# RWKV stage on eight cores: the delta rule on raw keys, with the inverse squared norms multiplied in where strips and removals leave PSUM

## The chip, the cores and the metric

One Trainium2 chip, all 8 cores, one program. Every core computes its own 256 tokens of a 2048-token prompt and one sample sequence of 4 tokens. The time is that of the slowest core, in device microseconds.

## The reference, cut to what matters

Two layers of a decoder trunk. The even layer mixes tokens with RWKV-7 (8 heads of 64) and with gated linear attention, the odd one with a causal convolution. The change lies in RWKV-7, whose state follows the delta rule along a key of length one:

```python
kk = k * k_k
kk = kk / jnp.maximum(jnp.sqrt(jnp.sum(kk * kk, axis=-1, keepdims=True)), 1e-12)
k = k * (1.0 + (a - 1.0) * k_a)

def _rwkv_step(S, inp):
    r, w, k, v, kk, a = inp
    sa = jnp.einsum('bhvk,bhk->bhv', S, -kk)
    S = S * w[:, :, None, :] + sa[..., None] * (kk * a)[:, :, None, :] + v[..., None] * k[:, :, None, :]
    return S, jnp.einsum('bhvk,bhk->bhv', S, r)
```

The unit key `kk` stands twice in the removal, in `sa` and in `kk * a`, so the product carries one over the squared norm of the raw key.

## The kernel before

Each core runs the whole prefix again rather than exchange states: stages `gla_prefix_stage`, `rwkv_stage`, `gla_main_stage`, `out_stage` and `conv_stage`, with a barrier of all engines between them. The change lies in `rwkv_stage` and its `rwkv_step`.

The RWKV stage handles nine blocks: seven prefix blocks of 256 tokens (0 to 6; of block 6 the last chunk of 64 is an output too), the core's own block (7) and the sample (8). `rwkv_step(step, ...)` is a software pipeline written by hand. In a step, block e = step is projected and its keys are prepared, block i = step - 1 has its chunk products built and its 64x64 triangular matrices inverted, and block c = step - 2 runs the recurrence over its four chunks of 64 tokens. So step 0 has only e, step 1 e and i, steps 2 to 8 all three, 9 and 10 the rest. Steps whose block e has own tokens (6, 7 and 8) are marked by `own_e`. Every step issues a list of instructions to each engine, in program order, and semaphores order the engines among themselves.

Tiles are channels on partitions (two heads on 128) and tokens on the free axis, four pairs of heads (`u`) side by side: `kx` the raw key, `sg` and `cs` decay and its running sum, `t1` and `t0` scratch, `aa` the gate, `vx` the value. `kx`, `sg`, `cs` and `t1` are views of one tile, which the profile and the instruction lists name `work`; `t0` appears as `t`; the 4-token sample has `sample_work` instead.

Preparing a block's keys, part by part:

- TensorE projects nine jobs of 128 columns (L781). ScalarE scales the previous token's row (`previous`, L1064), and VectorE mixes it in (`mix`, L1195). Jobs 1 to 4 are keys, 5 to 8 values. Job j of `project` reuses a bank of job j - 2 and waits for the mix of that one.
- Two LoRA products (L798) feed ScalarE's sigmoids (L1096).
- `squared` (L1102): ScalarE squares the key times `k_k`, four activations of 128x256.
- `square_sums` (L805): TensorE multiplies the squares with `bones`, a block matrix of ones, in two matmuls of 512 moving columns. Every channel's row of PSUM then holds its head's sum.
- `clamp` (L1229): VectorE takes the maximum with 1e-24. `key_norm` (L1117, L1119): ScalarE takes Ln and then Exp of minus one half of it. Ln and Exp lie in different function tables, so each is led by an ACT_TABLE_LOAD; so are the sigmoids and `exps`.
- `unit_keys` (L1255): VectorE multiplies raw key, `k_k` and inverse norm.
- `rated` (L1261) multiplies with the gate, `rates` (L1267) and `zeds` (L1275) with the decays. The results are B (`aa`), K (`t0`) and Z (`Zc`).
- `exps` (L1107 to L1113): decays from their running sums; in own steps a further Exp (L1109) into `t1`, for `own_r` (L1215 to L1222), in which VectorE weights and decays r.

Products and inverse: `products` (L852) multiplies Z with B and with K; `keep_products` copies the transposed Z-B block, the strip, out of PSUM (L1308, tile `LT`) and masks the Z-K block (L1309, tile `L2`). SyncE stores the strips in a scratch array, loads them back in another layout (`IL`), and GpSimd forms the inverse of the 32x32 diagonal blocks in 31 dependent pairs of operations (L1397, L1400). SyncE stores and reloads that (`XT`, L748, L751), VectorE transposes it (`turn`, L1288), and in the next step TensorE merges it (L895, L904). One set of `IL` and inverse buffers serves all blocks.

Recurrence, per chunk: TensorE reads the state with Z on top of the masked values (L829, L963), VectorE copies that (`R`, L1341), TensorE multiplies with the inverse (L993), VectorE copies the removals (`U`, L1347), TensorE forms the change of the state (L976, L1013) and VectorE adds and decays (L1355, L1360). Between these TensorE runs the projections of block e.

VectorE's and ScalarE's share of block e is cut into a list `pend`, and `run_pending` issues it up to the next `None` at each place in the recurrence.

Of the kernel before, what the change touches and what calls it, by code (L numbers as in the profile page):

```python
# [31 lines left out]
P = 128  # L32
# [36 lines left out]
for _name, _w in (("eps", 8), ("ident", P), ("ones", P), ("later", P), ("bones", P), ("before", C), ("upto", C),  # L69
# [14 lines left out]
                    "a_tmp a_tanh a_sig a_exp a_eb a_sq a_t1 a_Y a_T1 v_h v_lt v_A v_mix v_R v_U v_S v_Sn v_cs v_max v_kkn "  # L84
# [3 lines left out]
def build(nc, A):  # L88
    ctx = ExitStack()
    with ctx:  # L90
# [434 lines left out]
        def rwkv_stage():  # L525

            c1 = ExitStack()
            with c1:
# [7 lines left out]
                    "a_tanh": "tanh_done", "a_sig": "sigmoid_done", "a_exp": "decay_exp_done", "a_eb": "own_decay_exp_done", "a_sq": "key_squared", "a_t1": "key_norm_done",  # L536
                    "a_Y": "outputs_kept", "a_T1": "merge_left_kept",
                    "v_h": "block_normalised", "v_lt": "strips_kept", "v_A": "chunk_products_masked", "v_mix": "mixed", "v_R": "state_read_kept",
                    "v_U": "removals_kept", "v_S": "state_done", "v_Sn": "state_changed", "v_cs": "log_decay_summed", "v_max": "key_sums_clamped", "v_kkn": "key_normalised",
# [13 lines left out]
                    "Zc": [sb(f"Zc{i}", P, NCH, RU, C) for i in range(2)], "Zs": sb("Zs", P, 1, RU, C), "Bs": sb("Bs", P, 1, RU, C),  # L553
                    "Ks": sb("Ks", P, 1, RU, C), "Vs": sb("Vs", P, 1, RU, C),
# [46 lines left out]
        def rwkv_step(step, B, Z, n0):  # L601
# [58 lines left out]
            if i is not None:  # L660
# [4 lines left out]
                MRi = B["MR4"] if i == OWNB else B["MR1"]  # L665
                npair = (ni + 1) // 2
            if c is not None:
# [4 lines left out]
                S, ebC = B["S"][c == SAMPLE], B["ebC"][c % 3]  # L672
                outs = range(first_out(c), nch)
# [92 lines left out]
            def tensor(pe):  # L766
# [1381 lines left out]
```

## Time and profile before

| | us |
|---|---|
| runs of the kernel before (three) | 1061.86, 1066.06, 1069.87 |
| median | 1066.06 |
| profiled execution, span of its slowest core (core 0) | 1062.7 |
| spans of the eight cores | 1045.1 to 1062.7 |
| TensorE busy in it | 932.0 |
| VectorE, ScalarE, GpSimd busy | 490.2, 341.5, 260.4 |

For the profiled execution only the span is listed, so it is its own time here. Times inside the trace count from the start of the span. The RWKV stage takes about 181 to 788 us of it. In the rows, PE is TensorE (PEld its weight loads), DVE VectorE, ACT ScalarE, POOL GpSimd and SP SyncE. In a timeline row, what stands in brackets is the idle time of that engine just before the row, and what ended it.

### The profile page before, as it was taken

Reading aid. Unit: us, or ns where it says so; the run is one execution under the profiler, and the core shown is the slowest. Engines: PE = TensorE matmul, PEld = TensorE weight load, DVE = VectorE, ACT = ScalarE, POOL = GpSimd, SP = SyncE. Lnnn points to the kernel's source line nnn. Section 1 sums busy time; section 2 is a strip of 40 time slices with the busy share of each in tenths; the row PEclk is TensorE's granted clock in tenths of the full one; section 3 lists DMA queues with packets and bytes.
Section 4 is the critical chain, followed back from the end, with each engine's and each line's share of the span. In section 5 each row is a group of like instructions: output and inputs, shape, how many; then the busy total and the mean of one; then the engine's idle time right before and its main releaser. Section 6 shows DMA issues by size and latency. Waiting matters only on the chain. (4 is left out here: it accounts for less than half of the span.)

```text
span 1062.7 us, 20388 instructions; the slowest of 8 cores (1045.1 to 1062.7 us)
## 1 busy us (share of the span) xinstructions
PE 932.0 (88%) x8566; PEld 704.1 (66%) x8566; DVE 490.2 (46%) x1060; ACT 341.5 (32%) x718; POOL 260.4 (25%) x596
## 2 busy tenths in 40 slices
PE   4998999989399999999897987988976898997886
PEld 2654557877287777777676766666755676775775
DVE  1222351354537365555628266222136103999642
ACT  3333322436125352524333352131123213220231
POOL 0000001007354362708272451804300000000003
PEclk9999999999699999999999999998967699998987
DMA  8599100011121213030201332141128284000001
GB/s 259 171 324 299 25 35 18 24 25 46 26 66 22 72 18 74 8 77 10 33 20 21 91 100 72 61 118 33 22 85 279 68 286 159 2 2 7 0 1 41
DMA packets 88928, 82.32 MB, mean 77 GB/s; under 512 B 64610, under 2 KB 81028, under 8 KB 87172
## 3 DMA queue, kind: packets, MB, share of 16 engines
q1 hardware_dynamic: 86388, 72.09, 24.1%
q10 hardware_dynamic: 2448, 8.91, 2.6%
q8 instruction: 68, 1.11, 0.4%
q14 instruction: 24, 0.20, 0.1%
HBM read 74.41 MB, written 6.58 MB: 76 GB/s over the span
## 5 line engine op out<-in xcount | busy, mean ns | idle before, releaser
L1397 POOL TENSOR_TENSOR It<-IL,X 128x126 f32<-128x126 f32 (+22 forms) x279 | 111.3, 399 | 260.4 <-DMA IL<-tmp_LX 239.2
L781 PE MATMUL bank<-block_lora_state,projection_weights 128*128 128x257 f32 x576 | 136.0, 386 | 3.8 <-DVE vx L1195 2.2
L1400 POOL TENSOR_TENSOR X<-X,It 128x126 f32<-128x126 f32 (+22 forms) x279 | 122.7, 440 | 21.9
L781 PEld LDWEIGHTS bank<-block_lora_state,projection_weights 128*128 128x128 f32 x576 | 106.0, 189 | 22.8 <-issue 4.5
L781 PE MATMUL bank<-odd_block,projection_weights 128*128 128x257 f32 x432 | 101.6, 385 | 4.1 <-DVE odd_block L1297 2.3
L781 PEld LDWEIGHTS bank<-odd_block,projection_weights 128*128 128x128 f32 x432 | 79.6, 189 | 18.5 <-DVE vx L1195 4.8
L1915 DVE SCALAR_TENSOR_TENSOR work<-work,ccw 128x256 f32<-128x256 f32 x192 | 76.8, 481 | 0.0
L1064 ACT ACTIVATE tmp<-bank,rpar 128x256 f32<-128x256 f32 x64 | 29.6, 470 | 144.0 <-PE bank L781 144.0
L820 PE MATMUL bank<-Hm,projection_weights 128*128 128x293 f32 (+1 forms) x272 | 73.9, 425 | 1.8 <-ACT work L1089 1.0
L296 PE MATMUL bank<-Wkg,xT 128*128 128x272 f32 x224 | 61.3, 431 | 10.0 <-DMA xT<-in_xp 9.3
L820 PEld LDWEIGHTS bank<-Hm,projection_weights 128*128 128x128 f32 (+1 forms) x272 | 49.9, 188 | 19.3 <-issue 5.1
L296 PEld LDWEIGHTS bank<-Wkg,xT 128*128 128x128 f32 x224 | 45.1, 207 | 23.3 <-DMA xT<-in_xp 9.3
L1749 PE MATMUL bank<-Hm,Wc 128*128 128x293 f32 (+1 forms) x240 | 58.5, 400 | 0.0
L1195 DVE SCALAR_TENSOR_TENSOR work<-bank,omm,tmp 128x256 f32<-128x256 f32 x32 | 15.4, 482 | 82.8 <-ACT tmp L1064 82.8
L1749 PEld LDWEIGHTS bank<-Hm,Wc 128*128 128x128 f32 x240 | 45.4, 189 | 11.5
L321 PE MATMUL bank<-xk,kd 128*128 128x512 f32 x112 | 51.8, 605 | 0.6 <-DVE kd L477 0.6
L1749 PE MATMUL bank<-Hm,projection_weights 128*128 128x293 f32 (+1 forms) x144 | 38.9, 433 | 10.0 <-DVE work L1898 7.6
L1997 POOL TENSOR_SCALAR block_lora_state<-rstd_r_residual,cvec 128x261 f32<-128x261 f32 x8 | 7.5, 942 | 161.5 <-DVE rstd_r_residual L1986 161.5
L1377 POOL MEMSET XT<- 128x1024 f32 x2 | 1.8, 953 | 179.1 <-POOLq L105 179.1
L852 PE MATMUL bank<-Zc,aa 64*64 64x64 f32 x512 | 16.1, 248 | 30.9 <-DVE Zc L1275 12.4
L1749 PEld LDWEIGHTS bank<-Hm,projection_weights 128*128 128x128 f32 x144 | 29.6, 208 | 18.8 <-DVE work L1898 8.0
L1663 PE MATMUL bank<-mixed,WO 128*128 128x293 f32 x128 | 34.4, 423 | 3.2 <-PEq L105 3.2
(318 smaller groups left out, 1557.8 us busy)
## 6 DMA issues: line engine op xcount, KB each, us to landing
projection_weights<-in_w_gla ACTq DMA_DIRECT2D x17, 512.0 KB
Wc<-in_w_odd SPq DMA_DIRECT2D x5, 1536.0 KB, 19.9
xk<-in_xt SPq DMA_DIRECT2D x6, 1024.0 KB, 10.0
xT<-in_xp SPq DMA_DIRECT2D x6, 1024.0 KB, 12.9
projection_weights<-in_w_rk SPq DMA_DIRECT2D x1, 4608.0 KB, 25.6
IL<-tmp_LX SPq DMA_DIRECT2D x18, 256.0 KB, 4.4
projection_weights<-in_w_odd SPq DMA_DIRECT2D x1, 4608.0 KB, 31.5
block_lora_state<-in_xp SPq DMA_DIRECT2D x4, 1028.0 KB, 8.4
```

The costliest lines, as they stand in the source:

```text
L296: mm = nc.tensor.matmul(psA[i % 2][:, 0:KGW], xT[g % 2][:, k, o:o + P], Wkg[:, k, :], start=(k == 0), stop=(k == KT - 1))
L321: mm = nc.tensor.matmul(psG[u][x][:, :], kd[i % 2][:, u * P:(u + 1) * P], xk[g % 3][:, h, x * 512:(x + 1) * 512], start=(i == 0), stop=(i ...
L781: mm = nc.tensor.matmul(pj(j)[:, 0:nproj], W[:, j, k * P:(k + 1) * P], rhs[:, k, :], start=(k == 0), stop=(k == KT - 1))
L820: mm = nc.tensor.matmul(PJ[j % 2][0:m, 0:MC], Wb[:, j % JO, x * P:x * P + m], Hm[:, x, :], start=(x == 0), stop=(x == KT - 1))
L852: mm = nc.tensor.matmul(PA[x % 2][h][lo:hi, o:o + C], src[hl:hh, q, u, :], Rt[hl:hh, u, r0:r0 + C] if own else Zi[hl:hh, q, u, :], start=T ...
L1064: nc.scalar.activation(dst[:, 0:n], src[:, 0:n], ACT.Copy, scale=m).then_inc(a_tmp, 1)
L1195: nc.vector.scalar_tensor_tensor(dst, now, om, before, ALU.mult, ALU.add).then_inc(v_mix, 1)
L1397: nc.gpsimd.tensor_tensor(It[:, 0:mc, 0:w], IL[:, j:j + 1, j + 1:INV].to_broadcast([P, mc, w]), X2[:, 0:mc, j:j + 1].to_broadcast([P, mc, ...
L1400: nc.gpsimd.tensor_tensor(X2[:, 0:mc, j + 1:INV], X2[:, 0:mc, j + 1:INV], It[:, 0:mc, 0:w], ALU.add).then_inc(p_inv, 1)
L1663: mm = nc.tensor.matmul(bank[t % 4][:, 0:MC], WO[:, x, t * P:(t + 1) * P], O[:, x, :], start=(x == 0), stop=(x == KT - 1))
L1749: mm = nc.tensor.matmul(dst[:, 0:MC - lo], w, H2[:, x, lo:MC], start=(x == 0), stop=(x == KT - 1))
L1915: nc.vector.scalar_tensor_tensor(a[:], src, cw[:, t, d:d + 1], a[:], ALU.mult, ALU.add).then_inc(Z["v_tap"], 1)
```

## The change

The keys are no longer brought to length one. ScalarE writes the key times `k_k` into `t1` (four copies with a scale) and squares that in one activation over 1024 columns into `t0`. TensorE sums the squares with the roles of the operands swapped: the squares of 64 tokens are stationary, two columns of `bones` move, and the sums of 256 tokens land as 16 columns with tokens on partitions. VectorE clamps these and takes the reciprocal (tile `rn`, one of three; `rnS` for the sample). B and Z are then made from the raw key, and the inverse squared norm, one number per token and head, is multiplied in where the strip and where the removals are read from PSUM; both have tokens on partitions. `key_norm`, `clamp` and `unit_keys` are gone, `rated` stands earlier in VectorE's list, and in own steps `exps` stands ahead of `squared`, which waits for `own_r`, since both use `t1`.

```diff
                 def square_sums():
-                    pe.wait_ge(a_sq, n0.a_sq + RU)
+                    pe.wait_ge(a_sq, n0.a_sq + RU + 1)
                     pe.wait_ge(a_sig, n0.a_sig + 2 * RU)
-                    for x in range(2):
-                        nc.tensor.matmul(PQ[x][:, 0:2 * n], bones, squares(t0, x), start=True, stop=True).then_inc(s_ssq, 1)
+                    for q in range(max(1, n // C)):
+                        for u in range(RU):
+                            lo = (u % 2) * C
+                            o = 4 * q + (u // 2) * 2
+                            mm = nc.tensor.matmul(PQ[0][lo:lo + tw, o:o + 2], t0[:, q, u, :], bones[:, 0:P:C], start=True, stop=True, skip_group_check=True)
+                    mm.then_inc(s_ssq, 1)
...
                 def squared():
                     act.wait_ge(v_mix, n0.v_mix + 5)
+                    if own_e:
+                        act.wait_ge(v_rd, n0.v_rd + 1)
                     for u in range(RU):
-                        nc.scalar.activation(t0[:, :, u, :], kx[:, :, u, :], ACT.Square, scale=par[:, u, R_KK:R_KK + 1]).then_inc(a_sq, 1)
+                        nc.scalar.activation(t1[:, :, u, :], kx[:, :, u, :], ACT.Copy, scale=par[:, u, R_KK:R_KK + 1]).then_inc(a_sq, 1)
+                    act.wait_ge(a_sq, n0.a_sq + RU)
+                    nc.scalar.activation(t0[:], t1[:], ACT.Square).then_inc(a_sq, 1)
...
-                def key_norm():
-                    act.wait_ge(v_max, n0.v_max + 2)
-                    nc.scalar.activation(t1[:], t1[:], ACT.Ln, scale=2.0 ** LN_UP).then_inc(a_t1, 1)
-                    act.wait_ge(a_t1, n0.a_t1 + 1)
-                    nc.scalar.activation(t1[:], t1[:], ACT.Exp, scale=-0.5, bias=eps_of(E_UP)).then_inc(a_t1, 1)
...
-                def clamp():
-                    if own_e:
-                        dve.wait_ge(v_rd, n0.v_rd + 1)
-                    for x in range(2):
-                        dve.wait_ge(s_ssq, n0.s_ssq + x + 1)
-                        nc.vector.tensor_scalar(squares(t1, x), PQ[x][:, 0:2 * n], 1e-24, None,
-                                                ALU.max).then_inc(v_max, 1)
+                def inverse_norms():
+
+                    dve.wait_ge(s_ssq, n0.s_ssq + 1)
...
+                    else:
+                        nc.vector.tensor_scalar(B["rmx"][:], PQ[0][:, 0:16], 1e-24, None, ALU.max).then_inc(v_max, 1)
+                        dve.wait_ge(v_max, n0.v_max + 1)
+                        nc.vector.reciprocal(B["rn"][e % 3][:], B["rmx"][:]).then_inc(v_max, 1)
...
-                def unit_keys():
-                    dve.wait_ge(a_t1, n0.a_t1 + 2)
-                    for u in range(RU):
-                        nc.vector.scalar_tensor_tensor(t1[:, :, u, :], kx[:, :, u, :], par[:, u, R_KK:R_KK + 1], t1[:, :, u, :], ALU.mult, ALU.mult).then_inc(v_kkn, 1)
...
                 def rated():
 
-                    dve.wait_ge(v_kkn, n0.v_kkn + RU)
+                    dve.wait_ge(a_sq, n0.a_sq + RU)
...
-                        nc.vector.tensor_copy(LTi[:, 4 * q:4 * q + 4, :].rearrange("p (g h) t -> p h g t", h=2), heads(src, 2)).then_inc(v_lt, 1)
+                        nc.vector.tensor_tensor(LTi[:, 4 * q:4 * q + 4, :].rearrange("p (g h) t -> p h g t", h=2), heads(src, 2),
+                                                rni[:, 4 * q:4 * q + 4].rearrange("p (g h) -> p h g", h=2).unsqueeze(3).to_broadcast([P, 2, 2, C]), ALU.mult).then_inc(v_lt, 1)
...
-                    nc.vector.tensor_copy(B["U"][q % 2][:], PR[:, 256:512]).then_inc(v_U, 1)
+                    nc.vector.tensor_tensor(B["U"][q % 2].rearrange("p (g v) -> p g v", g=4), PR[:, 256:512].rearrange("p (g v) -> p g v", g=4),
+                                            rnc[:, 4 * q:4 * q + 4].unsqueeze(2).to_broadcast([P, 4, C]), ALU.mult).then_inc(v_U, 1)
```

ScalarE's list in a step with a whole prefix block (steps 2 to 5), before, from the squares to the last of the value jobs; `work` in L1117 and L1119 is `t1`:

```order
L1102 ACTIVATE t<-work,rpar 128x4x64 x4
L1107 ACT_TABLE_LOAD
L1107 ACTIVATE ebC<-work 128x16
L1112 ACTIVATE work<-work 128x1024
L1113 ACTIVATE work<-work 128x1024
L1117 ACT_TABLE_LOAD
L1117 ACTIVATE work<-work 128x1024
L1119 ACT_TABLE_LOAD
L1119 ACTIVATE work<-work,K 128x1024
L1064 ACTIVATE tmp<-bank,rpar 128x256 x4
```

And now:

```order
L1107 ACTIVATE work<-work,rpar 128x4x64 x4
L1109 ACTIVATE t<-work 128x1024
L1114 ACT_TABLE_LOAD
L1114 ACTIVATE ebC<-work 128x16
L1119 ACTIVATE work<-work 128x1024
L1120 ACTIVATE work<-work 128x1024
L1067 ACTIVATE tmp<-bank,rpar 128x256 x4
```

One activation of 1024 columns stands behind the four scaled ones; two table loads and two activations of 1024 columns ahead of the value jobs are gone.

ScalarE's list in step 6, where block 6 has an own chunk, before (L1109 is the own Exp):

```order
L1102 ACTIVATE t<-work,rpar 128x4x64 x4
L1107 ACT_TABLE_LOAD
L1107 ACTIVATE ebC<-work 128x16
L1109 ACTIVATE work<-work 128x256
L1112 ACTIVATE work<-work 128x1024
L1113 ACTIVATE work<-work 128x1024
```

And now (L1116 is the own Exp):

```order
L1114 ACT_TABLE_LOAD
L1114 ACTIVATE ebC<-work 128x16
L1116 ACTIVATE work<-work 128x256
L1119 ACTIVATE work<-work 128x1024
L1120 ACTIVATE work<-work 128x1024
L1107 ACTIVATE work<-work,rpar 128x4x64 x4
L1109 ACTIVATE t<-work 128x1024
```

The key's copies and its square have moved behind all the exponentials; steps 7 and 8 have the same order.

VectorE's list in step 2, from the copy R of chunk 2 to that of chunk 3, before:

```order
L1341 COPY Rs<-bank 128x2x2x64
L1229 TENSOR_SCALAR work<-bank 128x512 x2
L1236 TENSOR_SCALAR t<-aa,rpar,omm 128x4x64 x4
L1347 COPY Us<-bank 128x256
L1195 SCALAR_TENSOR_TENSOR vx<-bank,omm,tmp 128x4x64
L1240 TENSOR_TENSOR t<-work,t 128x1024
L1195 SCALAR_TENSOR_TENSOR vx<-bank,omm,tmp 128x4x64
L1355 TENSOR_TENSOR Sn<-bank,Sp 128x2x2x64
L1360 TENSOR_TENSOR Sp<-Sn,ebC 128x256
L1255 SCALAR_TENSOR_TENSOR work<-work,rpar 128x4x64 x4
L1341 COPY Rs<-bank 128x2x2x64
```

And now:

```order
L1344 COPY Rs<-bank 128x2x2x64
L1235 TENSOR_SCALAR rmx<-bank 128x16
L1237 RECIPROCAL rn<-rmx 128x16
L1243 TENSOR_SCALAR t<-aa,rpar,omm 128x4x64 x4
L1350 TENSOR_TENSOR Us<-bank,rn 128x256
L1196 SCALAR_TENSOR_TENSOR vx<-bank,omm,tmp 128x4x64
L1247 TENSOR_TENSOR t<-work,t 128x1024
L1196 SCALAR_TENSOR_TENSOR vx<-bank,omm,tmp 128x4x64
L1359 TENSOR_TENSOR Sn<-bank,Sp 128x2x2x64
L1364 TENSOR_TENSOR Sp<-Sn,ebC 128x256
L1263 TENSOR_TENSOR aa<-work,aa 128x1024
L1344 COPY Rs<-bank 128x2x2x64
```

The two clamps have become two operations of 16 columns, the four unit keys are gone, and `rated` (aa<-work,aa), which stood behind the copy R of chunk 3 and the gained keys' decay, stands in their place.

## Rows read from the trace of the kernel before

**Rows 1.** Windows by step, core 0: stretch (us), length, busy time per engine, PEclk, DMA share, GB/s.

```profile
275.00:291.00 16.00, 8.24 (x148) 6.95 (x144) 4.50 (x11) 2.16 (x4) 1.48 (x5) 0.52 0.22 34
...
344.00:402.00 58.00, 54.27 (x768) 42.81 (x762) 32.72 (x62) 23.26 (x39) 27.21 (x63) 1.00 0.19 43
```

**Rows 2.** Timeline of PE, steps 0 to 2: start, us, line, tiles, count [idle before <-releaser].

```profile
206.70 10.60 PE L781 MATMUL bank<-block_lora_state,projection_weights 128*128 128x257 f32 x48
...
225.69 0.70 PE L852 MATMUL bank<-Zc,aa 64*64 64x64 f32 x16 [2.38 <-DVE Zc L1275]
...
274.73 0.71 PE L852 MATMUL bank<-Zc,aa 64*64 64x64 f32 x16 [10.03 <-DVE Zc L1275]
...
286.38 0.71 PE L852 MATMUL bank<-Zc,aa 64*64 64x64 f32 x16 [7.76 <-DVE L L1309]
```

**Rows 3.** Timeline of DVE, step 0 and the start of step 2.

```profile
215.72 1.67 DVE L1255 SCALAR_TENSOR_TENSOR work<-work,rpar 128x256 f32<-128x256 f32 x4 [3.21 <-ACT work L1119]
...
283.98 1.43 DVE L1288 STREAM_TRANSPOSE XA<-XT 32x512 f32<-32x512 f32 x2 [8.91 <-DMA XT<-tmp_LX]
```

**Rows 4.** Timeline of ACT, step 2.

```profile
321.84 1.71 ACT L1102 ACTIVATE t<-work,rpar 128x256 f32<-128x256 f32 x4
...
327.66 1.28 ACT L1117 ACT_TABLE_LOAD   x1
...
328.96 1.06 ACT L1117 ACTIVATE work<-work 128x1024 f32<-128x1024 f32 x1
...
332.38 0.82 ACT L1064 ACTIVATE tmp<-bank,rpar 128x256 f32<-128x256 f32 x2
```

**Rows 5.** Timeline of PE, step 2 and start of step 3; last row from step 8.

```profile
323.60 1.98 PE L805 MATMUL bank<-t,K 128*128 128x512 f32 x4 [0.58 <-ACT t L1102]
...
333.41 2.01 PE L781 MATMUL bank<-block_lora_state,projection_weights 128*128 128x257 f32 x8 [0.95 <-DVE vx L1195]
...
335.84 0.46 PE L963 MATMUL bank<-Sp,Zc 64*64 64x64 f32 x16 [0.42 <-DVE Sp L1360]
...
343.56 0.41 PE L852 MATMUL bank<-Zc,t 64*64 64x64 f32 x16
...
346.35 0.46 PE L852 MATMUL bank<-Zc,aa 64*64 64x64 f32 x16 [0.88 <-DVE L L1309]
...
692.36 0.51 PE L805 MATMUL bank<-sample_work,K 128*128 128x8 f32 x4
```

**Rows 6.** Timeline of DVE, end of step 2 and start of step 3.

```profile
335.61 1.67 DVE L1255 SCALAR_TENSOR_TENSOR work<-work,rpar 128x256 f32<-128x256 f32 x4
...
343.69 1.43 DVE L1288 STREAM_TRANSPOSE XA<-XT 32x512 f32<-32x512 f32 x2
...
345.55 0.41 DVE L1308 COPY LT<-bank 128x256 f32<-128x256 f32 x1
...
345.88 0.41 DVE L1309 TENSOR_TENSOR L<-bank,K 128x256 f32<-128x256 f32 x1
```

**Rows 7.** Timeline of SP's DMA issues, step 2: store of strips, load of the inverse.

```profile
290.21 1.94 SPq L734 DMA_DIRECT2D tmp_LX<-LT  x4
...
337.12 2.45 SPq L751 DMA_DIRECT2D XT<-tmp_LX  x4
```

**Rows 8.** Timelines of PE and DVE, step 6.

```profile
557.80 1.98 PE L805 MATMUL bank<-t,K 128*128 128x512 f32 x4 [0.57 <-ACT t L1102]
...
563.30 0.68 PE L993 MATMUL bank<-Rs,XT 64*64 64x64 f32 x16 [1.78 <-DVE Rs L1341]
...
582.29 0.46 PE L852 MATMUL bank<-Zc,aa 64*64 64x64 f32 x16 [3.00 <-DVE rstd_r_residual L1370]
...
562.48 0.42 DVE L1222 TENSOR_TENSOR rstd_r_residual<-rstd_r_residual,work 128x256 f32<-128x256 f32 x1
```

**Rows 9.** Timelines of PE and DVE, step 7.

```profile
626.68 0.68 PE L993 MATMUL bank<-Rs,XT 64*64 64x64 f32 x16 [1.58 <-DVE Rs L1341]
...
625.06 1.23 DVE L1222 TENSOR_TENSOR rstd_r_residual<-rstd_r_residual,work 128x1024 f32<-128x1024 f32 x1
```

More of the change, by code:

```diff
@@ L553, in rwkv_stage @@
                     "Zc": [sb(f"Zc{i}", P, NCH, RU, C) for i in range(2)], "Zs": sb("Zs", P, 1, RU, C), "Bs": sb("Bs", P, 1, RU, C),
+                    "rn": [sb(f"rn{i}", P, 16) for i in range(3)], "rnS": sb("rnS", P, 4), "rmx": sb("rmx", P, 16),
                     "Ks": sb("Ks", P, 1, RU, C), "Vs": sb("Vs", P, 1, RU, C),
@@ L1222, in own_r @@
                         nc.vector.tensor_tensor(own_columns(Rt), own_columns(Rt), own_chunks(t1), ALU.mult).then_inc(v_rd, 1)
-                def clamp():
-                    if own_e:
-                        dve.wait_ge(v_rd, n0.v_rd + 1)
-                    for x in range(2):
-                        dve.wait_ge(s_ssq, n0.s_ssq + x + 1)
-                        nc.vector.tensor_scalar(squares(t1, x), PQ[x][:, 0:2 * n], 1e-24, None,
-                                                ALU.max).then_inc(v_max, 1)
+                def inverse_norms():
+                    dve.wait_ge(s_ssq, n0.s_ssq + 1)
+                    if e == SAMPLE:
+                        for x, (lo, hi) in enumerate(halves):
+                            rows = slice(lo, lo + n)
+                            nc.vector.tensor_scalar(B["rmx"][rows, 0:4], PQ[0][rows, 0:4], 1e-24, None, ALU.max).then_inc(v_max, 1)
+                            dve.wait_ge(v_max, n0.v_max + 2 * x + 1)
+                            nc.vector.reciprocal(B["rnS"][rows, :], B["rmx"][rows, 0:4]).then_inc(v_max, 1)
+                    else:
+                        nc.vector.tensor_scalar(B["rmx"][:], PQ[0][:, 0:16], 1e-24, None, ALU.max).then_inc(v_max, 1)
+                        dve.wait_ge(v_max, n0.v_max + 1)
+                        nc.vector.reciprocal(B["rn"][e % 3][:], B["rmx"][:]).then_inc(v_max, 1)
                 def gains():
-                    dve.wait_ge(s_ssq, n0.s_ssq + 2)
+                    dve.wait_ge(s_ssq, n0.s_ssq + 1)
                     for u in range(RU):
@@ L1323, in vector @@
                     if c is None:
-                        pend = [(mix, 1), (mix, 2), (mix, 3), (mix, 4), (sums,), (mix, 5), (clamp,), (gains,), (mix, 6), (gained_keys,), (unit_keys,), (rated,), (mix, 7),
+                        pend = [(mix, 1), (mix, 2), (mix, 3), (mix, 4), (sums,), (mix, 5), (inverse_norms,), (gains,), (mix, 6), (gained_keys,), (rated,), (mix, 7),
                                 (normalise, 0, KT), (keys,), (rates,), (zeds,), (mix, 8), (turn,)]
@@ L1328, in vector @@
                                 (normalise, 4, 6), (mix, 3), None, (normalise, 6, 8), (mix, 4), None, (sums,), (own_r,), None,
-                                (clamp,), (gains,), None, (mix, 5), (gained_keys,), (mix, 6), None, (unit_keys,), None,
-                                (keys,), (rated,), (mix, 7), None, (rates,), (zeds,), None, (turn,), (mix, 8), None]
+                                (inverse_norms,), (gains,), None, (mix, 5), (gained_keys,), (mix, 6), None, (rated,), None,
+                                (keys,), (mix, 7), None, (rates,), (zeds,), None, (turn,), (mix, 8), None]
                 def run_pending():
@@ L1376, in gpsimd @@
                     for x in (*B["XT"], B["S"][0], B["Zs"], B["Bs"], B["Ks"], B["Vs"]):
-                        ins = nc.gpsimd.memset(x[:], 0.0)
-                    ins.then_inc(p_zero, 1)
+                        nc.gpsimd.memset(x[:], 0.0)
+                    nc.gpsimd.memset(B["rnS"][:], 1.0).then_inc(p_zero, 1)
                 if e == SAMPLE:
```

26 lines of the change are left out of this document (13 added, 13 removed).

## The prediction

> **What bounds the kernel now.** I read the busy share in 40 slices first, which puts the RWKV stage between about 181 and 788 us, then windows by step, then the timelines of TensorE, ScalarE, VectorE and SyncE inside single steps. The stage is eleven steps of a software pipeline. In a middle step (344 to 402) TensorE is busy 54.27 of 58 us at a granted clock of 1.00, VectorE 32.72, ScalarE 23.26 and POOL 27.21 [rows 1]: TensorE's queue sets the pace, and only what it waits for counts. The reader is to see four kinds of place.
>
> Steps 0 and 1 have no recurrence to fill TensorE. The products of step 1 start at 225.69 after 2.38 us of waiting for the z keys (Zc, VectorE), those of step 2 at 274.73 after 10.03 us, and the second item of step 2 waits another 7.76 us [rows 2]. Behind that last wait stands no arithmetic: VectorE's transpose of the inverse waited 8.91 us for a DMA [rows 3], the end of the loop strips, store, POOL inverse, load, which began with the strips of step 1.
>
> Steps 2 to 5 are full. In step 2 TensorE waits 0.58 us for the squares (323.60), 0.95 for a mix that VectorE could only do after ScalarE's key norm (333.41), 0.42 for the state (335.84) and 0.88 for VectorE's eviction of the products (346.35) [rows 5]. The mix is late because its ScalarE half ran at 332.38, behind Ln, Exp and two table loads [rows 4]; the eviction is late because VectorE has a full queue up to there [rows 6].
>
> The inverse loop has little slack: strips are stored from 290.21, the load of the inverse is issued from 337.12 for 2.45 us [rows 7], and the transpose that needs it ran at 343.69 [rows 6], some 4 us after the last issue.
>
> Steps 6 to 8 (blocks with own tokens) add the decayed r. There TensorE starts the square sums at 557.80 and then waits 1.78 us for a copy that stands behind own_r in VectorE's queue; its last piece, the multiplication of L1222, ends at 562.90 [rows 8]. Step 7 has the same picture, L1222 ending at 626.29 and a wait of 1.58 [rows 9].
>
> **The change part by part.** *ScalarE, squares.* Four squarings took 1.71 us in a row [rows 4]. Now four copies of that shape take the same 1.71, and one Square over 1024 columns follows: 1.06, the price of a function over that shape (L1117) [rows 4], plus about 0.1 for the hand-over. The square sums start 1.15 us later in every whole block; the 0.58 of rows 5 shows that nothing covers it.
>
> *TensorE, square sums.* Two matmuls of 512 columns, four passes in the trace since an f32 matmul stands as two, held TensorE 1.98 us [rows 5]. Sixteen take their place, 64 stationary columns and 2 moving ones, so 32 passes; no row has that form. From below: the 64-column matmuls of L852, 16 passes over four tiles of the array in 0.41 us [rows 5], make 32 passes 0.8 us. From above: the sample's four passes with 128 stationary columns took 0.51 [rows 5], so 32 take 4.1, and half of that for half the columns is 2.0. I take 1.6, nearer to the upper row because these passes use two tiles and not four: 0.35 less than before. The Trainium skill (TensorE: Matmul & The Clock Gate, Part 3) says that weight loads overlap running matmuls only where row groups differ, and all 16 use every row; the L852 passes, which do differ, are no proof against it. By that rule each pass would pay its own load, and the sums would lie at the upper bound or above it.
>
> *ScalarE, key norm.* Ln, Exp and two table loads go: 1.28 + 1.06 + 1.28 + about 1.1 = 4.7 us, between 327.66 and 332.38 [rows 4], less the 1.15 that the squares took. The mix is then no longer late, and 0.95 + 0.42 of TensorE's waits go [rows 5].
>
> *VectorE.* The unit keys (1.67 us, L1255 [rows 6]) and two clamps go; a 16-column maximum and a reciprocal come, some 0.4 us together as an estimate. The rated keys move up. Of the 0.88 at 346.35 I count 0.6, because the state chain of the last chunk, which hangs on TensorE, then ends last in VectorE's queue. The strips and the removals are multiplied instead of copied. A multiplication with a mask out of PSUM takes 0.41 beside a copy of 0.41 [rows 6]: nothing, four and four times per step; if a broadcast scalar cost a fifth more, 0.1 us each, it would lie behind TensorE's filling work except in the strips, 0.4 per step.
>
> Steps 2 to 5: 1.15 later, 0.35 shorter, 1.37 and 0.6 of waits gone: 1.17 us per step. The loop of rows 7 lets it through in three of them, and about half in one, in which a slower DMA was already last: **-4.1**. Bounds: 0 (the loop holds every step) and -6.
>
> *Steps 0 and 1.* In step 0 VectorE stood 3.21 us for ScalarE's Exp and then took 1.67 on unit keys [rows 3]. Both go, at most 4.9; but the next mix must wait for its projection, and of the three jobs that start at 206.70 and last 10.60 [rows 2] the second ends near 213.8, now 0.8 later. I count 3.3. TensorE then has no two gaps ahead of the products of step 1. Before, those ran at 0.70 us per 16 passes [rows 2] against 0.46 elsewhere [rows 5]: the lower clock level, and about 1.2 us more to gain. **-4.5**, bounds -2 and -6. The 10.03 of step 2 shortens too but gives nothing: the 8.91 us DMA wait behind it [rows 3] moves only with the strips of step 1.
>
> *Steps 6 to 8.* Here the squares stand behind the exponentials and wait for own_r, since both use the scratch t1. Step 6: own_r ends at 562.90, 1.71 of copies, 1.15 of Square: the sums start near 565.8 instead of 557.80, **8.0 later**. Against it: 0.35 shorter passes, the 1.78 wait, which is over by then [rows 8], about 0.8 of the later waits on mix and state (the pair of 0.95 and 0.42 in step 2, smaller here), and some 1.2 in VectorE's tail, where the bonus set the start of the next products (3.00 us waited at 582.29 [rows 8]). Net 3.9. Step 7: own_r ends at 626.29, sums near 629.2; before, they must have started near 621.3 (626.68 less 1.58, less the sums and four passes of projection): 7.9 later, less 0.35, 1.58, 1.5 and 1.6, net 2.9. In both, eight idle microseconds cost clock. After the 10.03 and 7.76 us gaps the stretch 275 to 291 ran at a mean of 0.52 [rows 1], so nearly all at 1.2 GHz; I count 1.5 us each, bounds 0 and 3. The Trainium skill (TensorE: Matmul & The Clock Gate, Part 1) says the same: idleness brings the half clock back. Step 8 has tiny tiles: one table load (1.28) and a few short operations now stand ahead of its sums (692.36 [rows 5]); about 0.7 remains, bounds 0 and 2. Sum: **+3.9 + 1.5 + 2.9 + 1.5 + 0.7 = +10.5**, bounds +5 and +17.
>
> **Sum.** -4.1 - 4.5 + 10.5 = +1.9 us. The trace's span is 1062.7, near the fastest of the three runs shown (1061.86); nothing beyond the span is listed for it. Put on the median 1066.06 this gives **1068 us**, own range 1061 to 1075.
>
> **The rivals.**
> A. *The clock holds* in steps 6 and 7, or VectorE's tail takes in more: 3 us less, 1065. For it: after the 3.00 us gap of step 6 the products still ran at 0.46 per 16 passes [rows 8]. Against it: that gap was far shorter.
> B. *The inverse loop binds* steps 2 to 5, so that nothing is gained there: 1072. For it: the slack of rows 7. Against it: the strips too are stored earlier in each step.
> C. *The late squares are paid in full.* Place: steps 6 to 8; price 8.0 + 7.9 + 2.0, less 0.7, plus 1.7 of clock twice, 20.6; with -8.6 from elsewhere +12: 1078. It decides if the copy wait and the later waits move along with the squares instead of vanishing.
> D. *The sixteen matmuls run strictly one after another* at the price of the sample's passes, 4.1 us: 2.5 more in seven blocks (0, 2 to 7), +17: 1085. For it: no row has the form. Against it: those passes load twice the columns. The rule of the Trainium skill named above (Part 3) points this way.
> E. *Faster.* The bounds -6 and -6 with only +5 to pay make -7, and -11 needs the long waits of steps 6 and 7 to be covered as well: 1055.
> That the change does nothing that shows (1066) is inside the forecast's range.
>
> **Chances.** Forecast 0.50, A 0.15, B 0.15, C 0.12, D 0.03, E 0.05. About 1% (10.7 us) is what a measurement of this kernel can tell from no change: the three runs lie 8 us apart. Faster by over 1% is E: 0.05. Slower by over 1% is D and most of C: 0.11. Within: 0.84. The range leaves out D, E and a little of C: 1058 to 1079.
>
> **What would show it.** In the changed kernel's timelines: square sums in steps 2 to 5 that wait about 1.7 us for a Square and then hold TensorE 1.2 to 2.0 us; no wait on a mix at the seventh projection; step 1 products near 222 at 0.46 per 16 passes; a TensorE gap of 8 to 9 us ahead of the square sums in steps 6 and 7, followed by a granted clock of one half. The prediction is wrong if those gaps are missing or cost over 8 us net each, if the sums take over 3 us, or if steps 2 to 5 come out longer than 58 us.

## The result and the profile after

| | before | after |
|---|---|---|
| median of 8 runs | 1065.13 us | 1074.97 us |
| lowest run | 1061.86 | 1070.20 |
| ratio of the times | | 1.0076, 95% interval 1.0056 to 1.0096 |
| profiled span, slowest core (core 0 in both) | 1062.7 | 1071.4 |

The change makes the kernel about 8 us slower: under 1%, but clear of the measurement. The forecast was 1068, that is +1.9. In the runs of the experiments further down single dies often ran longer at a lower granted clock (both runs behind the ratio of before_late_own_again are such), so those kernels are compared by the lengths of their steps, with the ratio beside them, and one row there has blanks.

Where the 8 us lie is read from one event that every step has: SyncE's first store of strips, of which the row at 290.21 [rows 7] is one (in step 2). Its time counts from the stage's first projection; a step runs from its store to the next step's, and the stage ends with the first matmul of `gla_main_stage`. Each figure is the median over the eight cores, and differences are taken before rounding, so the columns do not add up exactly.

| us | steps 0, 1 | 2 to 5 | 6 | 7 | 8 | 9, 10 | stage |
|---|---|---|---|---|---|---|---|
| before | 107.2 | 234.4 | 62.1 | 67.5 | 64.6 | 69.6 | 606.0 |
| after | 101.8 | 233.2 | 68.3 | 71.3 | 68.8 | 69.1 | 613.3 |
| difference | -5.5 | -1.3 | +6.2 | +3.8 | +4.1 | -0.5 | +7.3 |
| predicted | -4.5 | -4.1 | +5.4 | +4.4 | +0.7 | 0 | +1.9 |

Two columns are far from their terms, 2 to 5 and 8. (Behind the stage core 0 also takes 5.3 us longer up to the last product of `conv_stage` and 4.8 less from there on; the change touches neither, and the profile of the fastest kernel below does not repeat the longer stretch.)

**Steps 0 and 1.** The timeline of TensorE, steps 1 and 2 after (the tiles answer to [rows 2]):

```profile
223.18 0.46 PE L855 MATMUL bank<-Zc,aa 64*64 64x64 f32 x16 [0.71 <-DVE Zc L1277]
...
281.40 0.71 PE L855 MATMUL bank<-Zc,aa 64*64 64x64 f32 x16 [10.48 <-DVE L L1312]
```

The products of step 1 come at 0.46 instead of 0.70, after a wait of 0.71 instead of 2.38. The second item of step 2 waits 10.48, longer than the 7.76 of before: counted from the stage's start the first products of step 2 come 9.1 us earlier (93.2 to 84.1), and this item, which stands behind the turned inverse, 6.5 (104.9 to 98.4).

**Steps 2 to 5.** The timeline of TensorE at the square sums of steps 2 and 4 after, answering to the first row of [rows 5]:

```profile
319.52 1.10 PE L807 MATMUL bank<-K,t 128*64 128x2 f32 x32 [1.45 <-ACT t L1109]
...
320.55 2.01 PE L780 MATMUL bank<-block_lora_state,projection_weights 128*128 128x257 f32 x8
...
434.55 1.51 PE L807 MATMUL bank<-K,t 128*64 128x2 f32 x32 [1.66 <-ACT t L1109]
...
435.99 3.79 PE L780 MATMUL bank<-block_lora_state,projection_weights 128*128 128x257 f32 x8
...
440.76 4.26 PE L780 MATMUL bank<-block_lora_state,projection_weights 128*128 128x257 f32 x16
```

The sixteen matmuls (x32 in the trace) are short: from their start to the next projection 1.03 us in step 2 (319.52 to 320.55), where before took 1.82. They wait 1.45 for the Square instead of 0.58 (1.45 to 1.68 over all cores and steps 2 to 5). In step 2 eight projection matmuls then take 2.01; in step 4 they take 3.79, the sixteen behind the next state product 4.26. The windows say what that is (columns as in [rows 1]; the figure behind POOL's count is the granted clock):

```profile
319.50:323.50 4.00, 3.98 (x58) 3.37 (x59) 3.21 (x9) 3.86 (x5) 3.37 (x9) 1.00 0.02 4
...
378.00:382.00 4.00, 4.00 (x27) 3.07 (x26) 1.85 (x6) 2.25 (x3) 2.48 (x10) 0.70 0.00 0
...
437.00:442.00 5.00, 5.00 (x26) 3.66 (x25) 2.14 (x6) 1.61 (x3) 3.46 (x13) 0.51 0.00 0
```

1.00 in step 2, 0.70 and 0.51 in steps 3 and 4: TensorE at its lower level of 1.2 GHz for most of these stretches, without an idle moment in them. Grouped by line over four steps, after (283 to 518) and then before (290 to 525):

```profile
L780 PE MATMUL bank<-block_lora_state,projection_weights 128*128 128x257 f32 x288 | 71.7, 398 | 0.0
...
L780 PE MATMUL bank<-odd_block,projection_weights 128*128 128x257 f32 x288 | 72.0, 399 | 0.0
...
L855 PE MATMUL bank<-Zc,aa 64*64 64x64 f32 x272 | 7.9, 233 | 1.4 <-DVE L L1312 1.4
...
L966 PE MATMUL bank<-Sp,Zc 64*64 64x64 f32 x256 | 7.4, 229 | 1.6 <-DVE Sp L1364 1.0
...
L807 PE MATMUL bank<-K,t 128*64 128x2 f32 x128 | 5.0, 207 | 6.2 <-ACT t L1109 6.2
```

```profile
L781 PE MATMUL bank<-block_lora_state,projection_weights 128*128 128x257 f32 x288 | 69.1, 387 | 1.8 <-DVE vx L1195 1.8
...
L781 PE MATMUL bank<-odd_block,projection_weights 128*128 128x257 f32 x288 | 69.1, 387 | 1.8 <-DVE vx L1195 1.8
...
L852 PE MATMUL bank<-Zc,aa 64*64 64x64 f32 x256 | 7.2, 227 | 4.5 <-DVE L L1309 4.5
...
L963 PE MATMUL bank<-Sp,Zc 64*64 64x64 f32 x256 | 7.4, 229 | 2.6 <-DVE Sp L1360 2.0
...
L805 PE MATMUL bank<-t,K 128*128 128x512 f32 x16 | 7.9, 618 | 2.3 <-ACT t L1102 2.3
```

Read the two together. The wait for a mix (1.8 at the projections of either input tile) is gone, the wait for the products' eviction has fallen from 4.5 to 1.4, that for the state from 2.6 to 1.6; the sums hold TensorE 5.0 instead of 7.9. Against that the sums' own wait grew from 2.3 to 6.2, and the projections took 71.7 and 72.0 instead of 69.1 for each tile's 288. That last difference is the clock. The step lengths show its price: over all cores, the eight steps of steps 2 to 5 whose clock stayed up behind the sums (seven in step 2, and step 4 of core 3) took 56.6 to 57.3 us, the 23 of steps 3 to 5 whose clock fell 58.2 to 60.0.

VectorE's new multiplications cost nothing. In after's timeline the removals and the strip take what the copy took (0.41, [rows 6]):

```profile
333.14 0.41 DVE L1350 TENSOR_TENSOR Us<-bank,rn 128x256 f32<-128x256 f32 x1
...
338.73 0.41 DVE L1310 TENSOR_TENSOR LT<-bank,rn 128x256 f32<-128x256 f32 x1
```

**Steps 6 to 8.** TensorE in steps 6 and 7 after (answers to [rows 8, 9]), then VectorE's own_r and ScalarE's copies and Square of step 6:

```profile
559.93 1.87 PE L807 MATMUL bank<-K,t 128*64 128x2 f32 x32 [8.66 <-ACT t L1109]
...
561.73 3.46 PE L780 MATMUL bank<-block_lora_state,projection_weights 128*128 128x257 f32 x8
...
628.84 1.87 PE L807 MATMUL bank<-K,t 128*64 128x2 f32 x32 [7.62 <-ACT t L1109]
...
630.64 3.86 PE L780 MATMUL bank<-Hm,projection_weights 128*128 128x262 f32 x8
```

```profile
556.55 0.44 DVE L1223 TENSOR_TENSOR rstd_r_residual<-rstd_r_residual,work 128x256 f32<-128x256 f32 x1
```

```profile
557.09 1.70 ACT L1107 ACTIVATE work<-work,rpar 128x256 f32<-128x256 f32 x4 [1.10 <-DVE rstd_r_residual L1223]
...
558.82 1.06 ACT L1109 ACTIVATE t<-work 128x1024 f32<-128x1024 f32 x1
```

The squares start when own_r (L1223) has ended, 1.10 us after ScalarE was ready, and the sums wait 8.66 and 7.62. In that wait the clock falls: the sums take 1.87, eight projections 3.46 and 3.86. From the step's store, the sums of step 6 came 8.3 us later than before and those of step 7 7.6 later on core 0 (7.9 and 7.6 by the median; 8.0 and 7.9 predicted).

In step 8 the timeline of TensorE shows something that the prediction had no term for:

```profile
663.22 0.40 PE L855 MATMUL bank<-rstd_r_residual,aa 64*64 64x64 f32 x12 [0.83 <-issue]
...
668.59 0.90 PE L883 MATMUL bank<-K,vx 128*128 128x128 f32 x3 [2.83 <-issue]
...
671.67 5.24 PE L823 MATMUL bank<-Hm,projection_weights 128*16 128x293 f32 x16
...
702.70 0.25 PE L807 MATMUL bank<-K,sample_work 128*4 128x2 f32 x8 [2.65 <-ACT sample_work L1109]
```

Twice TensorE waits for nothing that the profile shows ("issue"), 0.83 and 2.83; the projection behind it, at a mean granted clock of 0.78, takes 5.24 for its group (4.69 before, at 0.87). Before, the same place had a single such wait of 0.34. The sample's square sums then wait 2.65.

### The profile page after: what moved, and what is told of

Read it like the earlier page. It is cut to its first block and busy times, and to the rows that moved or that the text cites. A ratio compares the mean times of both kernels' runs of the same rounds, so it can differ in the third digit from the quotient of the medians.

```text
span 1071.4 us, 20784 instructions; the slowest of 8 cores (1060.4 to 1071.4 us)
## 1 busy us (share of the span) xinstructions
PE 938.3 (88%) x8794; PEld 713.2 (67%) x8794; DVE 471.8 (44%) x1026; ACT 310.2 (29%) x691; POOL 259.6 (24%) x597
## 5 line engine op out<-in xcount | busy, mean ns | idle before, releaser
L780 PE MATMUL bank<-block_lora_state,projection_weights 128*128 128x257 f32 x576 | 140.2, 394 | 1.5 <-PEq L105 1.5
L1404 POOL TENSOR_TENSOR X<-X,It 128x126 f32<-128x126 f32 (+22 forms) x279 | 119.6, 429 | 21.9
L780 PEld LDWEIGHTS bank<-block_lora_state,projection_weights 128*128 128x128 f32 x576 | 108.2, 194 | 19.5 <-issue 2.6
L780 PE MATMUL bank<-odd_block,projection_weights 128*128 128x257 f32 x432 | 104.4, 393 | 0.0
L823 PE MATMUL bank<-Hm,projection_weights 128*128 128x293 f32 (+1 forms) x272 | 74.3, 427 | 1.7 <-ACT work L1092 1.0
L1753 PE MATMUL bank<-Hm,Wc 128*128 128x293 f32 (+1 forms) x240 | 58.5, 400 | 0.0
L1753 PEld LDWEIGHTS bank<-Hm,Wc 128*128 128x128 f32 x240 | 45.4, 189 | 11.5
L1753 PE MATMUL bank<-Hm,projection_weights 128*128 128x293 f32 (+1 forms) x144 | 40.8, 449 | 8.6 <-DVE work L1902 6.2
L1667 PE MATMUL bank<-mixed,WO 128*128 128x293 f32 x128 | 36.8, 447 | 3.2 <-PEq L105 3.2
L780 PE MATMUL bank<-Hm,projection_weights 128*128 128x262 f32 x144 | 37.5, 410 | 0.0
## 6 DMA issues: line engine op xcount, KB each, us to landing
Wc<-in_w_odd SPq DMA_DIRECT2D x5, 1536.0 KB, 18.6
```

What stands on the lines that cost most here:

```text
L780: mm = nc.tensor.matmul(pj(j)[:, 0:nproj], W[:, j, k * P:(k + 1) * P], rhs[:, k, :], start=(k == 0), stop=(k == KT - 1))
L823: mm = nc.tensor.matmul(PJ[j % 2][0:m, 0:MC], Wb[:, j % JO, x * P:x * P + m], Hm[:, x, :], start=(x == 0), stop=(x == KT - 1))
L1404: nc.gpsimd.tensor_tensor(X2[:, 0:mc, j + 1:INV], X2[:, 0:mc, j + 1:INV], It[:, 0:mc, 0:w], ALU.add).then_inc(p_inv, 1)
L1667: mm = nc.tensor.matmul(bank[t % 4][:, 0:MC], WO[:, x, t * P:(t + 1) * P], O[:, x, :], start=(x == 0), stop=(x == KT - 1))
L1753: mm = nc.tensor.matmul(dst[:, 0:MC - lo], w, H2[:, x, lo:MC], start=(x == 0), stop=(x == KT - 1))
```

## The experiments

Theory 1 as it stood before the first of them ran: the late own squares cost steps 6 to 8; the extra Square behind the copies makes TensorE wait and thereby lowers the clock in steps 3 to 5; and the gap in step 8 belongs to the longer TensorE program. The rivals are in the expectations. The table is that of the result, for the kernels of the experiments.

| us | 0, 1 | 2 to 5 | 6 | 7 | 8 | 9, 10 | stage | ratio to before |
|---|---|---|---|---|---|---|---|---|
| before_late_own_again | 107.1 | 234.5 | 68.6 | 72.9 | 64.4 | 69.7 | 617.5 | 1.033 (1.024 to 1.042) |
| before_late_square | 108.4 | 236.7 | 62.2 | 67.4 | - | - | - | - |
| before_split16 | 108.5 | 237.0 | 63.5 | 66.3 | 67.2 | 69.2 | 611.0 | 1.002 (0.996 to 1.008) |
| after_twice | 105.6 | 240.0 | 72.0 | 71.9 | 67.5 | 69.1 | 626.8 | 1.024 (1.015 to 1.033) |
| direct8 | 100.8 | 231.0 | 62.2 | 64.8 | 68.3 | 69.4 | 596.6 | 0.988 (0.970 to 1.006) |
| direct16_again | 100.4 | 225.5 | 61.9 | 64.3 | 66.9 | 69.2 | 587.4 | 0.983 (0.977 to 0.989) |

### direct16: no copies, squares where they were

```diff
-                    if own_e:
-                        act.wait_ge(v_rd, n0.v_rd + 1)
                     for u in range(RU):
-                        nc.scalar.activation(t1[:, :, u, :], kx[:, :, u, :], ACT.Copy, scale=par[:, u, R_KK:R_KK + 1]).then_inc(a_sq, 1)
-                    act.wait_ge(a_sq, n0.a_sq + RU)
-                    nc.scalar.activation(t0[:], t1[:], ACT.Square).then_inc(a_sq, 1)
+                        nc.scalar.activation(t0[:, :, u, :], kx[:, :, u, :], ACT.Square, scale=par[:, u, R_KK:R_KK + 1]).then_inc(a_sq, 1)
...
-                    nc.vector.tensor_tensor(aa[:], t1[:], aa[:], ALU.mult).then_inc(v_ba, 1)
+                    for u in range(RU):
+                        nc.vector.scalar_tensor_tensor(aa[:, :, u, :], kx[:, :, u, :], par[:, u, R_KK:R_KK + 1], aa[:, :, u, :], ALU.mult, ALU.mult).then_inc(v_ba, 1)
```

`zeds` is written like `rated`, and in own steps `squared` stands ahead of `exps` again. The sixteen matmuls and the multiplications at strips and removals stay.

> Changed kernel without the scaled copies: ScalarE squares the raw key with its scale as the kernel before did (four activations, 1.71 us), own steps square ahead of the exponentials again, and VectorE multiplies k_k in with rated and zeds (eight operations of 256 columns in place of two of 1024, about 1.2 us more per step). Theory 1: the changed kernel lost its gain in three places, the late squares of steps 6 to 8 (stage +6.2, +4.1 and +1.3 us), the Square behind the copies in steps 2 to 5 (sums wait 1.45 to 1.67 us instead of 0.58, and after that wait the granted clock falls to 0.51 to 0.70 in steps 3 to 5, 1.5 to 2.4 us each), and a gap in step 8 in which TensorE waits for nothing shown (2.8 us on core 0). This kernel takes the first two away and leaves the third: sums wait about 0.6 us, no half clock after them, 1046 to 1052 us. Theory 2: the clock falls because of the 32 short passes themselves; then it still falls in steps 3 to 5 and the time is 1054 to 1060. Theory 3: the inverse loop binds as soon as the steps get shorter than about 57 us: then the z keys or the transpose wait for a DMA in steps 2 to 5, each step stays at 57 to 58, and the time is 1056 to 1062.

> The kernel of direct16 once more, for a time on a quieter chip: on its undisturbed cores the first run had a stage of 585 to 588 us where the kernel before has 599 to 607 and the changed one 612 to 616. Theory 1 (copies, late Square and late own squares were the whole loss): 1040 to 1050 us, steps 2 to 5 at 55.6 to 56.6 us, no half clock behind the sums in steps 2 to 5. Rival: what steps 2 to 8 give is handed back in the stages behind by a lower clock there; then 1055 to 1062 with those stages longer than 275 us.

The first time gave a ratio of 0.992 (0.978 to 1.007), too wide to tell; the second 0.983 (0.977 to 0.989), which on 1065.13 makes 1047 us; its lowest run was 1044.77. TensorE of the second, step 4, then step 6 (core 3), and one row of VectorE's list (rated):

```profile
428.75 1.10 PE L807 MATMUL bank<-K,t 128*64 128x2 f32 x32 [0.58 <-ACT t L1105]
...
429.78 2.00 PE L780 MATMUL bank<-block_lora_state,projection_weights 128*128 128x257 f32 x8
...
544.99 1.10 PE L807 MATMUL bank<-K,t 128*64 128x2 f32 x32 [0.57 <-ACT t L1105]
...
550.29 1.12 PE L996 MATMUL bank<-Rs,XT 64*64 64x64 f32 x16 [2.26 <-DVE Rs L1340]
...
551.34 4.90 PE L780 MATMUL bank<-block_lora_state,projection_weights 128*128 128x257 f32 x16
```

```profile
437.81 1.67 DVE L1259 SCALAR_TENSOR_TENSOR aa<-work,rpar,aa 128x256 f32<-128x256 f32 x4
```

The sums wait 0.58, and eight projections behind them take 2.00: no lower clock. Counted over all cores and both profiles, no step from 2 to 5 (0 of 64) has a projection at the lower level among the fifteen matmuls behind the sums; in the changed kernel 23 of 24 have in steps 3 to 5, and 1 of 8 in step 2. Steps 2 to 5 fall by 7.7 us against the changed kernel, steps 6 and 7 by 6.4 and 7.0. VectorE's dearer `rated` (1.67 for 1.22) makes no step longer. Theory 1 holds for both places. Theory 3, the inverse loop, falls: steps 3 and 4 of this kernel take 55.7 and 55.9 us by the median. This kernel beats both: 18.6 us of stage below the kernel before, 25.9 below the changed one.

### before_late_own: the own order alone

```diff
+                    if own_e:
+                        act.wait_ge(v_rd, n0.v_rd + 1)
...
-                                (squared,), (exps,), (key_norm,),
+                                *(((exps,), (squared,)) if own_e else ((squared,), (exps,))), (key_norm,),
```

> Kernel before with one part of the change alone: in steps 6, 7 and 8 the exponentials stand ahead of the squares and the squares wait for own_r. Theory 1 (the late squares cost steps 6 to 8 of the changed kernel what they lost): sums of steps 6 and 7 start 6 to 8 us later, the clock falls to half behind the gap, stage +9 to +14 us, so 1075 to 1080. Theory 2 (the loss there comes from the new form of the sums or from the other edits): under +4 us.

> The kernel of before_late_own once more, for the same reason. Theory 1 (the late squares alone make the loss of steps 6 to 8): +10 to +13 us, 1075 to 1079, steps 2 to 5 at 58 to 59 us as before. Theory 2 (the loss needs the new sums): under +4 us.

Stage +11.5 (the first profile +13.6; its ratio, 1.010 with 0.988 to 1.032, tells little). Step 6 +6.5, step 7 +5.5, step 8 -0.2. TensorE in step 6:

```profile
561.39 3.37 PE L805 MATMUL bank<-t,K 128*128 128x512 f32 x4 [7.45 <-ACT t L1104]
...
564.59 1.90 PE L781 MATMUL bank<-block_lora_state,projection_weights 128*128 128x257 f32 x8
```

A wait of 7.45, then sums of 3.37 instead of 1.98: the lower clock, here inside the sums. So the order of `squared` and `exps` by itself explains steps 6 and 7 of the changed kernel, and none of step 8.

### before_late_square: the wait alone

```diff
+                    if not own_e:
+                        act.wait_ge(a_sq, n0.a_sq + RU)
+                        nc.scalar.activation(t1[:], t0[:], ACT.Square).then_inc(a_sq, 1)
```

TensorE waits for one count more. What the new activation writes is overwritten unread.

> Kernel before with one more activation of 1024 columns between the squares and their sums in blocks 0 to 5 (it squares the squares into a scratch that is overwritten later; nothing reads it), so that the sums wait about 1.7 us as in the changed kernel but keep their old form. Theory 1 (it is the wait that lowers the clock): in steps 2 to 5 1.1 us for the wait and, in most of them, 1.5 to 2.4 us at a granted clock of about one half: +8 to +13 us, 1073 to 1079. Theory 2 (it is the short passes): clock stays, +4 to +6 us, 1069 to 1072. If the inverse loop had slack to give, either is less by up to 1 us per step.

Its four runs (lowest 1089.02) give no ratio, so only the steps up to 7 are used, in which the profile is even over the cores. TensorE in step 4 on core 4, and the window around it:

```profile
444.27 1.98 PE L805 MATMUL bank<-t,K 128*128 128x512 f32 x4 [1.67 <-ACT work L1105]
...
446.09 1.90 PE L781 MATMUL bank<-block_lora_state,projection_weights 128*128 128x257 f32 x8
```

```profile
444.00:452.00 8.00, 7.73 (x44) 5.69 (x44) 4.99 (x9) 7.82 (x9) 6.67 (x18) 1.00 0.00 0
```

The same wait as in the changed kernel, 1.67, and the clock stays at 1.00; so in every step from 2 to 5 on every core (0 of 32). Cost: 2.2 us over four steps. My theory of the wait alone is wrong. With direct16 this fills a square: long wait and old sums, clock up; short wait and short passes, clock up; long wait and short passes, clock down.

### after_twice: the short passes doubled

```diff
-                    for q in range(max(1, n // C)):
+                    for q in [*range(max(1, n // C))] * 2:
```

> Changed kernel with its sixteen square-sum matmuls made twice over (the second pass writes the same sums again): what they cost by doubling them. Theory 1 (wait and short passes together lower the clock): 1.0 us more in each of blocks 2 to 5, and the clock falls to about half in step 2 as well and for as long or longer in steps 3 to 5: +7 to +14 us over the changed kernel, 1082 to 1089. Theory 2 (the wait alone does it): +4 to +7 us, step 2 stays at full clock. The gap of step 8 grows by 1 to 3 us if the number of TensorE's instructions sets it, and stays at 1.8 to 3.7 if not.

TensorE in step 4, core 1:

```profile
439.22 2.46 PE L807 MATMUL bank<-K,t 128*64 128x2 f32 x64 [1.66 <-ACT t L1109]
...
441.61 3.79 PE L780 MATMUL bank<-block_lora_state,projection_weights 128*128 128x257 f32 x8
```

Against the changed kernel steps 2 to 5 are 6.9 longer and the stage 13.5; of the 6.9 some 3.7 are the matmuls themselves (1.96 instead of 1.03 at full clock, four times). Steps 0 and 1, whose sums wait only 0.66, now have the lower clock too, on every core; step 2 stays up on three of eight and is down only briefly on three more, against both theories' simple form. More short passes bring the fall to steps that did not have it, so the passes take part in it.

### direct8: eight matmuls instead of sixteen

```diff
+                        for q in range(n // C):
+                            for g in range(2):
+                                o = 4 * q + 2 * g
+                                mm = nc.tensor.matmul(PQ[0][:, o:o + 2], t0[:, q, 2 * g:2 * g + 2, :], bones[:, 0:P:C], start=True, stop=True, skip_group_check=True)
```

Everything else is direct16.

> As direct16, but the square sums of a whole block are eight matmuls with 128 stationary columns (two heads' tokens at once) instead of sixteen with 64; the same 16 columns of sums come out. Theory 1: the sums hold TensorE 0.5 to 0.9 us instead of 1.1, TensorE's program has 8 instructions fewer per whole block, and the gap of step 8 shrinks: 1 to 5 us below direct16. Theory 2 (short passes lower the clock): fewer passes, so less of it, and again below direct16. Theory 3 (the inverse loop binds): equal to direct16 within 1 us.

All three expectations missed. TensorE in step 4 and its window, core 7:

```profile
426.75 1.95 PE L812 MATMUL bank<-K,t 128*128 128x2 f32 x16 [0.59 <-ACT t L1110]
...
428.55 3.37 PE L780 MATMUL bank<-block_lora_state,projection_weights 128*128 128x257 f32 x8
```

```profile
426.50:432.00 5.50, 5.25 (x26) 4.12 (x28) 4.30 (x9) 3.75 (x6) 4.82 (x9) 0.73 0.01 3
```

Half as many passes take 1.81 us to the next projection (426.75 to 428.55) instead of 1.03: 113 ns a pass instead of 32. And although the wait is only 0.59, the clock falls (0.73; 19 of 24 in steps 3 to 5; those 19 took 57.9 to 58.9 us, the five others 56.4 to 56.5). Steps 2 to 5 lose 5.6 of what direct16 had gained. So the wait of 1.5 is no condition of its own: a longer run of two-column passes does with less.

### before_split16: more instructions, same columns

```diff
-                        nc.tensor.matmul(PQ[x][:, 0:2 * n], bones, squares(t0, x), start=True, stop=True).then_inc(s_ssq, 1)
...
+                                    mm = nc.tensor.matmul(PQ[x][:, (4 * q + u) * C:(4 * q + u + 1) * C], bones, t0[:, 2 * x + q, u, :], start=True, stop=True)
+                        mm.then_inc(s_ssq, 1)
```

> Kernel before with the square sums of a whole block in sixteen matmuls of 64 moving columns instead of two of 512 (four instead of two for the sample): TensorE streams the same columns, but has 14 instructions more per step, as in the changed kernel. Theory 1 (the gap of step 8 comes from the longer TensorE program): the gaps in step 8 in which TensorE waits for nothing shown grow from 0 to 0.9 us on a core to 1.5 to 3.7, +1 to +3 us, 1067 to 1069. Theory 2 (they come from another place of the strips' DMAs in step 8): gaps as in the kernel before, time within 1 us of it. Either way the clock stays up behind the sums.

TensorE in step 3 and in step 8, core 4:

```profile
376.81 3.79 PE L810 MATMUL bank<-t,K 128*128 128x64 f32 x32 [0.40 <-ACT t L1108]
...
658.86 0.55 PE L886 MATMUL bank<-K,vx 128*128 128x128 f32 x3 [2.00 <-issue]
```

The issue waits of step 8 are there (1.9 to 3.1 us a core in all, from the step's store to the next; before 0 to 0.6), and step 8 is 2.6 longer. Every kernel with more TensorE instructions than before has them: after 1.5 to 3.7, direct16_again 1.3 to 2.4, direct8 1.8 to 3.9, after_twice 1.6 to 2.9; the kernels that keep before's TensorE program (before_late_own twice, before_late_square) 0 to 0.6 on 22 of 24 cores, 1.7 and 1.9 on the others. But they do not grow with the number of instructions. That they come with the longer program is shown; that the instructions arrive late, and where, is not.

The run shows one thing more. Its sums hold TensorE 3.79 us instead of 1.98, yet steps 3, 4 and 5 have before's 58.3 to 58.5 us. (Step 2 is 3.0 longer by the median, from five cores on which the lower clock that follows the long waits ahead of it lasted 9 to 13 us into the step, against under 1 on the other three. Core 1 of the changed kernel and cores 0 and 6 of direct16_again show the same.) Behind the sums the clock stayed up in 30 of the 32 steps. The waits on the mix and on the products' eviction shrank in return, from 0.9 and 1.4 us in step 3 of core 4 to 0 and 0.5. So in the kernel before, 1.8 us of TensorE in each step were free: ScalarE's and VectorE's chain set the pace as much as TensorE's queue.

## Why the prediction came out as it did

**The total** lay in the range, but at its very end: 1074.97 of 1061 to 1075. By the ratio the forecast was some 6 us low, through two misses with the same sign. That it stayed inside is luck.

**Steps 2 to 5, -4.1, measured -1.3: the step that failed.** Its parts in step 2: squares later by 0.87 (1.45 less 0.58; 1.15 predicted), sums shorter by 0.79 (0.35 predicted; rival D, serial passes at 4.1, is out at 1.03), waits on mix, state and eviction shorter by about 1.9 (1.97 predicted). Together -1.8, and step 2 itself came out 1.7 shorter (58.87 to 57.14). Steps 3, 4 and 5 gained only 0.1 to 0.2 and stayed at 58.3, above the 58 that the prediction had named as a sign of being wrong: against step 2 the lower clock took back some 1.6 us in each, 4.7 in all. The prediction charged the clock where TensorE idled for eight microseconds and not where it waited 1.5 and then ran 32 short passes. The square of experiments shows that for these passes it takes the two together. Without the lower clock, four steps like step 2 would have gained about 6.9 (an estimate, four times 1.73) and not 4.1: the passes cost less than assumed and the inverse loop held nothing back, which hid part of the missing term.

The premise that TensorE's queue alone sets the pace was half the picture: in before_split16 1.8 us more work on TensorE lengthened none of steps 3 to 5.

**Steps 0 and 1, -4.5, measured -5.5.** The term and its bounds held, and so did the products of step 1 at 0.46: counted from the stage's start they came 4.0 us earlier on core 0 (3.3 predicted), and the first strips 5.4, so that the clock gave 1.5 more (1.2 predicted).

**Steps 6 and 7, +5.4 and +4.4, measured +6.2 and +3.8.** Mechanism and size were right: sums 8.3 and 7.6 later, and a lower clock behind them. before_late_own shows the order as the cause. Rival A (the clock holds) is out, and rival C (paid in full) too: 8.3 and 7.6 later cost 6.2 and 3.8, clock included.

**Step 8, +0.7 within 0 to 2, measured +4.1.** A mis-sized term, out of its own bounds. The late sums of the sample cost about 1.3 on core 0 (from the first product with the inverse, at 669.31 before and 676.84 after, to the third, at 694.05 and 702.88, it is 24.74 and 26.04), within the bounds. The rest, 2.3 to 2.8, goes with the waits without a releaser that the longer TensorE program brings, for which the prediction had no term when it turned two matmuls into sixteen; direct16_again, whose own squares are not late, keeps it (+2.3), and before_split16 has it (+2.6).

**Rival B** (the inverse loop binds) is out by direct16_again's 55.7 us, and E (faster) by the result. What stays open: what spares step 2 the lower clock when steps 3 to 5 have it, and what TensorE waits for in step 8.

## What to carry to other kernels

Count what a moved operation does to the engine that waits for it, also where it only adds a microsecond: a short wait next to many tiny matmuls took back, through the clock, nearly all that the shorter chain had given in steps 3 to 5. When a tile is to be shared between two uses, look first whether the second use is needed at all: folding `k_k` into two VectorE operations removed the copies, the late Square and the late own steps at once. And price a rewritten matmul by its passes and its instructions, not by its columns.

## What the runs showed of the hardware

- A pass of 128x128 stationary f32 with 2 moving columns took 113 ns (1.81 us for 16); two passes of 64 stationary columns, which fill the two column halves, took 64 ns together (1.03 us for 32). The Trainium skill (TensorE: Matmul & The Clock Gate, Part 2, the part on LDWEIGHTS) sets a load by its columns, which gives 107 ns for 128 as an estimate; the 113 agrees. For 64 columns it would be 53 each, an estimate too, and 32 was measured. So the two halves' passes overlapped although both use all rows, and the sums came out near the prediction's lower bound of 0.8. The Trainium skill (TensorE: Matmul & The Clock Gate, Part 3, The mechanism) has weight loads overlap running matmuls only where row groups differ. The measured 32 speaks against that for this pair.
- TensorE fell to its lower clock without an idle gap of more than 1.7 us ahead (437 to 442 at 0.51), and in direct8 after 0.59. What it ran mattered beside how long it had waited. direct16_again shows the mirrored case in step 6 of core 3: short passes at 544.99, then a wait of 2.26 at 550.29, and sixteen projections at 4.90 instead of 3.75.
- Behind the streaming sums of before_late_own_again the clock came back sooner. In step 7 it was up 4.1 to 5.1 us after the sums began, over the eight cores, in the changed kernel 7.4 to 7.9 after; in step 6 2.8 to 6.1 against 4.8 to 7.7. The waits ahead were shorter too (6.0 to 7.1 against 7.6 in step 7), so that the form of the sums is the cause is not shown.
